# Early release of keys, cosines, half of x's low part and the gate block to weight loads, memory turned on chip, and the rotary behind the decay

**Profile.** How to read it: one execution, slowest core, us unless ns; L and a number is a source line. 1 busy time by engine, 2 the same in 40 slices (tenths; PEclk the granted TensorE clock), 3 DMA queues, 4 the chain that set the end, 5 groups by cost and what they waited for, 6 DMA issues and landing times.

```text
span 357.6 us, 4698 instructions; the slowest of 8 cores (336.1 to 357.6 us)
## 1 busy us (share of the span) xinstructions
PE 342.8 (96%) x1955; PEld 203.8 (57%) x1955; DVE 148.6 (42%) x313; ACT 109.9 (31%) x202; POOL 36.8 (10%) x26
## 2 busy tenths in 40 slices
PE   8989999995999999999899999999999999999996
PEld 7858676661776576688686352368745333333333
DVE  1739997799268792466663130001303000002003
ACT  3533526575237410665513011341031200005001
POOL 0105312223243030100000000000000000000000
PEclk9999999997699999999999989888887788888887
DMA  6999944763326649599999999999999999999000
GB/s 186 308 269 345 318 157 118 236 226 126 119 75 210 234 177 318 202 281 325 329 340 345 333 349 339 354 340 323 321 345 332 337 341 338 336 339 331 20 0 29
DMA packets 14069, 92.53 MB, mean 259 GB/s; under 512 B 1568, under 2 KB 2080, under 8 KB 4192
## 3 DMA queue, kind: packets, MB, share of 16 engines
q1 hardware_dynamic: 13680, 89.87, 75.5%
q0 software_dynamic: 368, 2.36, 2.2%
HBM read 91.96 MB, written 0.26 MB: 258 GB/s over the span
## 4 chain that ended last, share of the span: by engine, by line
PE 91%; DVE 4%; ACT 3%; issue 1%; DVEq 0%; ACTq 0%
PE banks L541 16%; PE banks L1028 10%; PE banks L512 8%; PE banks L514 7%; PE banks L513 7%; PE banks L1048 6%; PE banks L1033 4%; PE banks L652 3%; PE banks L980 2%; PE banks L964 2%; PE banks L1010 2%; PE banks L933 2%; PE banks L581 1%; PE banks L645 1%; PE banks L751 1%; PE banks L612 1%
## 5 line engine op out<-in xcount | busy, mean ns | idle before, releaser
L512 PE MATMUL banks<-xh,wlo 128*128 128x512 f32 x112 | 45.8, 409 | 1.1 <-ACT pads L1079 1.1
L514 PE MATMUL banks<-xh,whi 128*128 128x512 f32 x112 | 44.4, 396 | 0.0
L513 PE MATMUL banks<-xl,whi 128*128 128x512 f32 x112 | 44.4, 396 | 0.0
L1028 PE MATMUL banks<-slot,xnT 128*64 128x512 f32 x128 | 35.6, 708 | 0.0
L456 POOL TENSOR_TENSOR wlo<-slot,whi 128x1024 fp32r<-128x1024 f32 x11 | 27.5, 2500 | 55.0 <-ACT whi L1070 55.0
L512 PEld LDWEIGHTS banks<-xh,wlo 128*128 128x128 f32 x112 | 21.6, 192 | 7.4 <-issue 2.9
L541 PE MATMUL banks<-slot,xo 128*64 128x512 f32 x96 | 24.8, 643 | 0.0
L514 PEld LDWEIGHTS banks<-xh,whi 128*128 128x128 f32 x112 | 21.4, 191 | 4.7
L513 PEld LDWEIGHTS banks<-xl,whi 128*128 128x128 f32 x112 | 21.6, 193 | 4.2
L1048 PE MATMUL banks<-slot,hT 128*64 128x512 f32 x88 | 23.3, 699 | 0.0
L1739 DVE BATCH_NORM_STATS2 small<-banks 128x6 f32<-128x512 f32 x3 | 2.1, 699 | 50.6 <-PE banks L541 25.5
(11 more groups left out here) (330 smaller groups left out, 517.1 us busy)
## 6 DMA issues: line engine op xcount, KB each, us to landing
slot<-stream SPq DMA_DIRECT2D x48, 1024.0 KB, 13.9
slot<-ffn_main SPq DMA_DIRECT2D x16, 1024.0 KB, 17.5
slot<-ffn_down SPq DMA_DIRECT2D x11, 1024.0 KB, 20.3
slot<-ffn_rest SPq DMA_DIRECT2D x8, 768.0 KB, 13.8
slot<-stream SPq DMA_DIRECT2D x2, 512.0 KB, 7.1
xraw<-xT SPq DMA_DIRECT2D x2, 512.0 KB, 9.3
mT<-memT POOLq DMA_DIRECT2D x1, 1024.0 KB, 11.7
mN<-memN POOLq DMA_DIRECT2D x1, 1024.0 KB, 12.5
```

The lines of the kernel that those rows point to most:

```text
L512: mm(ps, lo[:, c], xh[:, k, :], start=k == 0, stop=False)
L513: mm(ps, hi[:, c], xl[:, k, :], start=False, stop=False)
L514: last = mm(ps, hi[:, c], xh[:, k, :], start=False, stop=k == KD - 1)
L1028: last = mm(pb[FF_BANK[i][b]][head(hf, T), :], x, w[:, 1024 * b + 512 * hf:1024 * b + 512 * hf + 512], start=k == 0, stop=k == KD - 1)
```

**Starting point.**

| | before |
|---|---|
| median of 3 runs | 361.99 us (361.89 to 362.2) |
| profiled execution's own time | 359.32 us |
| its span, slowest core (7) | 357.6 us |
| spans of the cores | 336.1 to 357.6 us, granted clock 0.985 to 0.903 |
| TensorE busy | 342.8 us, 96% |
| VectorE busy / ScalarE busy | 148.6 us, 42% / 109.9 us, 31% |
| DMA | 92.53 MB, mean 259 GB/s |

**Reference program.**

```python
def hybrid_mixer(x, ...):                      # D 1024, S 512, 4 heads of 128
    qkv, z, a, b, q_n, kv6, g_n, gate_a, gate_b = split(x @ w_in)
    qg, kg, vg = split(silu(causal_dwconv(qkv, conv_w)))      # 4 taps
    o_a = gated_delta_rule(l2norm(qg) * HD**-0.5, l2norm(kg), vg, g, sigmoid(b))   # chunks, decay
    y_a = (rmsnorm(o_a) * gdn_norm_w * silu(z)) @ w_up_gdn
    # q and keys are rotated (rope); compressed keys at every 16th position
    o_b = g0 * compressed_attn + g1 * selected_attn + g2 * window_attn
    y_b = o_b @ w_up_nsa
    return (sigmoid(gate_a) * y_a + sigmoid(gate_b) * y_b) @ w_mix_out

def memory_cross_attention(x, mem, wq, wk, wv, wo):            # mem: 256 x 1024, 4 heads of 256
    sc = (x @ wq) . (mem @ wk) * 256**-0.5
    return (softmax(sc) . (mem @ wv)) @ wo

x = layer_norm(ALPHA * x + hybrid_mixer(x))
x = layer_norm(ALPHA * x + memory_cross_attention(x))
x = layer_norm(ALPHA * x + (silu(x @ w_gate) * (x @ w_up)) @ w_down)   # d_ff 2816
```

**Modification.** Weight loads get other places: the key half of the convolved tensor (`kvT`), x's high and low first parts, the block that holds the decay, and the cosine and sine block are given to loads earlier. What is used of these later is copied first: the own chunk of the keys (`kown`), the cosines and sines of the own tokens and of the compressed positions. There are nineteen places in place of twenty. The transposed memory is no longer loaded; sixteen 128 x 128 turns on TensorE and four copies on VectorE make it from the other copy of memory, and two filler matmuls of the first norm go. Turned probabilities overwrite the probabilities. The first rotary of keys on VectorE stands behind the decay's subtractions in place of ahead of `key_rows(3)`.

```diff
@@ -40,6 +40,7 @@
 NORM_BANKS = ((2, 3), (4, 5), (2, 3))
+MT_BANK = (4, 6, 7, 1)
 NEG = -1.0e30
@@ -92,8 +93,8 @@
 NRING = 6
-FRESH = {("gb", 3): 6, ("mix", 3): 7, ("xq", 0): 8, ("xq", 1): 9, ("xq", 2): 10, ("xq", 3): 11, ("xk", 0): 12, ("xk", 1): 13,
-         ("xk", 2): 14, ("xk", 3): 15, ("xv", 0): 16, ("xv", 1): 17, ("ff", 10): 18, ("ff", 11): 19}
+FRESH = {("gb", 0): 6, ("gb", 3): 7, ("upa", 0): 8, ("upa", 1): 9, ("mix", 2): 10, ("mix", 3): 11, ("xk", 0): 12, ("xk", 1): 13,
+         ("xk", 2): 14, ("xk", 3): 15, ("xv", 0): 16, ("xv", 1): 17, ("ff", 11): 18}
 NSLOT = NRING + len(FRESH)
@@ -185,7 +186,6 @@
         Xodd = reg("Xodd", [P, H, R, T], GT)
-        decay_own = reg("decay_own", [P, H, T], 9.625)
         Zlast = reg("Zlast", [P, H, R, T], XT + 20)
@@ -208,12 +208,15 @@
         pn = reg("pn", [P, 4, S], AT + 8)
-        pT = reg("pT", [P, 2, R, 2 * P], AT + 16)
         vn = reg("vn", [P, 2, S], AT + 24)
...
         xown = reg("xown", [P, 512], AT + 32)
-        qraw, znraw = kdec[:, 0:3, 0:P], ktail[:, :, S - P:S]
+        qraw, znraw = kdec[:, 0:3, 0:P], reg("znraw", [P, 4, P], AT + 43.25)
+        decay_own, expq = ktail[:, :, S - P:S - T], ktail[:, :, S - T:S]
+        kown = reg("kown", [P, H, P], XT + 24)
+        own_cos, own_sin, cmp_cos, cmp_sin = (reg(f"turns{n}", [P, w], AT + 35.25 + at) for n, w, at in (
+            (0, T, 0), (1, T, 0.25), (2, N_CMP, 0.5), (3, N_CMP, 0.625)))
         qrT = reg("qrT", [P, H, T + 3], AT + 38)
@@ -232,7 +234,7 @@
         pcT = reg("pcT", [32, 2 * P], AT + 38)
-        w2s = reg("w2s", [P, 2, HD], XT + 24)
+        w2s = reg("w2s", [P, 2, HD], AT + 36)
         o_sq = reg("o_sq", [P, H, T], AT + 36)
@@ -244,7 +246,7 @@
         hT = reg("hT", [P, JF, 2, T], AT + 36)
-        mT = reg("mT", [P, KD, ML], GT)
+        mT = reg("mT", [P, KD, ML], XT + 16)
         mN = reg("mN", [P, 2, D], GT + 8)
@@ -255,8 +257,8 @@
-        SLOT_AT = [RT + 8 * n for n in range(NRING)] + [BT + 8, BT + 16, AT, BT, 9.25, GT + 32, GT + 16, GT + 24, XT + 8, XT + 16,
-                                                        AT + 8, AT + 16, GT, GT + 8]
+        SLOT_AT = [RT + 8 * n for n in range(NRING)] + [BT, BT + 8, AT, AT + 16, GT, 9.25, BT + 16, GT + 32, GT + 16, GT + 24,
+                                                        XT + 8, AT + 8, GT + 8]
         slots = [reg(f"slot{n}", [P, 2048], at) for n, at in enumerate(SLOT_AT)]
@@ -323,6 +325,7 @@
+        kown_done, mt_ps, mt_done = sem("kown_done"), sem("mt_ps"), sem("mt_done")
         turn_ps, turn_done = sem("turn_ps"), sem("turn_done")
@@ -410,32 +411,33 @@
             load(2)
+            loads(("q", 0), ("gb", 0))
+            sp.wait_ge(kk_ps, H)
+            sp.wait_ge(kown_done, 1)
+            loads(("gb", 0), ("gb", 3))
+            sp.wait_ge(v_tps, H)
+            loads(("gb", 3), ("upa", 0))
+            sp.wait_ge(win_ps, N_WIN)
+            loads(("upa", 0), ("mix", 0))
             sp.dma_start(w2s[:, :, :], w2).then_inc(own_loaded, 16)
-            loads(("q", 0), ("gb", 3))
-            sp.wait_ge(v_tps, H)
-            loads(("gb", 3), ("mix", 3))
+            loads(("mix", 0), ("mix", 2))
+            sp.wait_ge(z_ps, 2 * H)
+            sp.wait_ge(y_ps, 2 * H)
+            load(PLACE["mix", 2])
+            sp.wait_ge(rope_done, 5)
+            sp.wait_ge(win_roped, 2)
+            sp.wait_ge(ring_used, used("gb", 3))
+            loads(("mix", 3), ("xk", 0))
             sp.wait_ge(vs_ps, 2)
-            load(PLACE["mix", 3])
-            sp.wait_ge(win_ps, N_WIN)
-            load(PLACE["xq", 0])
-            sp.wait_ge(kq_ps, 1)
-            load(PLACE["xq", 1])
-            sp.wait_ge(qn_roped, 1)
-            sp.wait_ge(kc_done, 3)
-            sp.wait_ge(attn_done, 1)
-            load(PLACE["xq", 2])
+            load(PLACE["xk", 0])
             sp.wait_ge(wt_ps, H)
-            load(PLACE["xq", 3])
+            load(PLACE["xk", 1])
             sp.wait_ge(st_ps, R - 1)
-            load(PLACE["xk", 0])
+            load(PLACE["xk", 2])
             sp.wait_ge(v_ps, R)
-            loads(("xk", 1), ("xv", 0))
-            sp.wait_ge(pt_ps, 4)
-            load(PLACE["xv", 0])
+            loads(("xk", 3), ("xv", 1))
             sp.wait_ge(ob_ps, 1)
-            loads(("xv", 1), ("ff", 10))
-            sp.wait_ge(s_ps, 6)
-            load(PLACE["ff", 10])
+            loads(("xv", 1), ("ff", 11))
             sp.wait_ge(pm_ps, 4)
@@ -480,9 +482,6 @@
             pool.dma_start(xown[:, :], x_own).then_inc(xown_loaded, 16)
-            pool.wait_ge(z_ps, 2 * H)
-            pool.wait_ge(y_ps, 2 * H)
-            pool.dma_start(mT[:, :, :], memT).then_inc(mem_loaded, 16)
             pool.wait_ge(z_ps, H * len(LEVELS))
@@ -825,8 +824,9 @@
             pe.wait_ge(q_l2, 1)
+            pe.wait_ge(kown_done, 1)
             for h in range(H):
-                last = mm(pb[7][:, head(h, T)], kvT[:, h, chunk(R - 1)], qT[:, h, :], start=True, stop=True)
+                last = mm(pb[7][:, head(h, T)], kown[:, h, :], qT[:, h, :], start=True, stop=True)
             last.then_inc(kq_ps, 1)
@@ -867,7 +867,7 @@
                 for k in ks:
-                    last = mm(ob, vn[:, b, chunk(k)], pT[:, b, k, :], start=False, stop=(b, k) == (1, R - 1))
+                    last = mm(ob, vn[:, b, chunk(k)], pn[:, 2 * b:2 * b + 2, chunk(k)], start=False, stop=(b, k) == (1, R - 1))
                 return last
@@ -934,22 +934,37 @@
+            def turn_memory(n):
+
+                if n == 0:
+                    pe.wait_ge(mem_loaded, 16)
+                for k in range(2 * n, 2 * n + 2):
+                    for m in range(2):
+                        last = turn(pb[MT_BANK[n]][:, chunk(2 * (k % 2) + m)], mN[:, m, chunk(k)], ident)
+                last.then_inc(mt_ps, 1)
+
             def norm_turn(n, stat_bank, bank_pair):
...
                 norm_rows(n, 1)
-                if n < 3:
+                if n == 1:
+                    turn_memory(0)
+                if n == 2:
                     for _ in range(2):
                         mm(pb[bank_pair[0]][:, 0:256], ident, cst[:, 0:256], start=True, stop=True)
+                if n < 3:
                     turn_halves(bank_pair, xn, ln_done, n)
...
             halves(2, lambda k: xnT[:, k % 4, k // 4, :], "xq", 4, turned=TURN_N1)
+            turn_memory(1)
+            turn_memory(2)
             turn_halves((3, 0), xqH, halves_out, 1)
+            turn_memory(3)
@@ -984,11 +999,11 @@
                     wait_turned(TURN_Q, h)
+                pe.wait_ge(mt_done, (1, 1, 4, 4)[h])
                 half_load(4 + h, lambda k: xqT[:, k % 4, k // 4, :], "xk", h, h, h)
...
             pe.wait_ge(qkt_done, 2)
-            pe.wait_ge(mem_loaded, 32)
             mem_scores(0)
@@ -1256,8 +1271,7 @@
                 act.wait_ge(pt_ps, i + 1)
-                act.activation(pT[:, i // 2, :, chunk(i % 2)], pb[4 + i].rearrange("p (k q) -> p k q", k=R), ACT.Copy)\
-                   .then_inc(pt_done, 1)
+                act.activation(pn[:, i, :], pb[4 + i], ACT.Copy).then_inc(pt_done, 1)
@@ -1465,8 +1479,8 @@
             dve.wait_ge(rope_done, 1)
-            rope_keys(0)
             key_rows(3)
+            dve.tensor_copy(kown[:, :, :], kvT[:, 0:H, S - P:S]).then_inc(kown_done, 1)
             dve.wait_ge(ss_done, H)
@@ -1487,6 +1501,7 @@
                 last.then_inc(dmin_done, 1)
+            rope_keys(0)
@@ -1614,6 +1629,10 @@
+            ends = slice(CMP_LEN - 1, S, CMP_STRIDE)
+            dve.wait_ge(win_ps, N_WIN)
+            for to, of in ((own_cos, cosT[:, OWN:S]), (own_sin, sinX[:, OWN:S]), (cmp_cos, cosT[:, ends]), (cmp_sin, sinX[:, ends])):
+                dve.tensor_copy(to[:, :], of).then_inc(rope_done, 1)
             dve.wait_ge(own_turned, 1)
@@ -1654,7 +1673,8 @@
             dve.wait_ge(own_turned, 2)
-            rope(qnT[:, :, :], own_cos.unsqueeze(1).to_broadcast([P, H, T]),
+            dve.wait_ge(rope_done, 5)
+            rope(qnT[:, :, :], own_cos[:, :].unsqueeze(1).to_broadcast([P, H, T]),
                  lambda a, b: own_sin[a:b, :].unsqueeze(1).to_broadcast([b - a, H, T]), q_t2[:, :, :], qn_roped)
@@ -1672,9 +1692,8 @@
             dve.tensor_copy(vcmp[:, :], pb[6][0:32, 64:192]).then_inc(kc_done, 1)
-            ends = slice(CMP_LEN - 1, S, CMP_STRIDE)
             dve.wait_ge(kc_done, 1)
-            rope(kcmpT[:, 0:N_CMP], cosT[:, ends], lambda a, b: sinX[a:b, ends], kcmp_t[:, 0:N_CMP], kc_done)
+            rope(kcmpT[:, 0:N_CMP], cmp_cos[:, :], lambda a, b: cmp_sin[a:b, :], kcmp_t[:, 0:N_CMP], kc_done)
             dve.wait_ge(kq_ps, 1)
@@ -1756,7 +1775,9 @@
             norm(1, pb[7])
-
+            for n in range(4):
+                dve.wait_ge(mt_ps, n + 1)
+                dve.tensor_copy(mT[:, 2 * n:2 * n + 2, :].rearrange("p k m -> p (k m)"), pb[MT_BANK[n]]).then_inc(mt_done, 1)
```

(9 more changed lines are left out.)

**After the run.** The kernel now needs 1.1% less time.

The kernel with the change takes 358.59 us (median of 4 runs, 357.47 to 360.12), the kernel before 362.10 us (4 runs, 361.89 to 364.63): a ratio of 0.9886, 95% interval 0.9843 to 0.993, so 0.7% to 1.6% faster. The profiled execution took 357.47 us; its slowest core is core 3, with a span of 355.8 us, of which TensorE was busy 343.6 us (97%). The profiled execution before took 359.32 us, under all four that the median comes from, so the two profiles stand 1.85 us apart and the medians 3.5 us.

The account below looks back on a forecast made before the run. TensorE was taken to set the pace, with one long wait on the slowest core. From 362.0 us, 6.5 us for gap and clock came off and 1 us for memory turns was added: 356.5 us, range 353 to 360 us.

Parts of the forecast that it names:

- the rotary's place: Second broadcast of decay sums: idle 3.88 us behind head 3's key rows; moving the rotary behind the decay removes about 3.5 us.
- The size at its place: Around the second broadcast of decay sums: 3.5 us of gap plus 2.5 to 3.3 us of held clock, together about 6.5 us.
- The small copies are mostly idle time: On VectorE: the small copies take about 1 us, at times when it is mostly idle.
- The rotary fits its new place: VectorE's 6.86 us wait for key products: the whole rotary, some 4.8 us, fits, so nothing later should slip.
- Turns of memory cost 1 us: Sixteen turns take 1.8 us; about half hides where filler matmuls or waits for copies stood, leaving 1 us more.
- Early loads give nothing to the slowest core: Slowest core, where the change acts early: no TensorE wait is for a DMA, so earlier weights alone give nothing.
- the sum's end: Whole kernel: 6.5 us gained less 1 us added, 362.0 - 6.5 + 1 = 356.5 us.
- an earlier fall: Rival: TensorE falls to 0.81 clock some 45 us earlier, costing 8 to 9 us, about 364.5 us; slower: 0.07.

**Why the prediction was right, and where a term was off.**

The forecast was 356.5 us with 353 to 360; 358.59 us was measured, from 362.10 us before. The direction and the cause were right, the gain was 3.5 us in place of 5.5.

- *Main cause: the rotary's place.* Moving the first rotary of the keys behind the decay takes a wait of 3.9 us out of TensorE's way, and with it a stretch at half clock behind the wait. With only that line moved the cores are 4.3 to 5.8 us shorter than before in each class of clock; with it put back into the whole change, the cores whose clock falls to 0.81 are as long as before (357.6 against 357.7 us, 345.0 against 345.4 us). On the chip of the measurement it is such a core that sets the time, in every execution with figures by core.
- *The size at its place.* Said: 3.5 us of waiting and 2.5 to 3.3 us of clock, 6.5 us together. For the slowest core that was right. From the first decay sum to the first key product it took 17.4 us before; 14.1 to 14.2 us with the wait filled by matmuls that nobody reads, so that the clock held; and 10.8 to 10.9 us with only the rotary moved. So about 3.3 us were clock and 3.3 us waiting. But that core had lost nearly the most: the mean over the eight cores before was 15.8 us, of which the clock had 1.6.
- *The small copies are mostly idle time.* Wrong for one of them. VectorE's copy of the own keys (0.60 us) stands between the last key rows and the decay, in the chain that TensorE waits for: a wait for ScalarE's exponentials is 0.80 us where it is 0.42 without the copy, and the stretch takes 11.2 us at best, not 10.8. On 10 of 24 profiled cores of the kernels that have the copy and the moved rotary it took 12.8 us, because the clock fell to 0.50 after all; with the rotary moved alone it did on none of 16. No run took the copy out by itself. With it the slowest core gained 6.2 us in this stretch (17.4 to 11.2) and the mean core 4.0 us (15.8 to 11.8).
- *The rotary fits its new place.* Right: VectorE's wait for the key products went from 6.86 to 1.91 us, and the key products were not held up.
- *Turns of memory cost 1 us.* Too much. With the transposed memory loaded and no turns, a core with the same early times reached the down weights at the same 312.4 us, and TensorE waited 0.7 us for ScalarE's copies where the turns had stood. Over all cores that can be compared the turns cost 0.2 us in the mean and 0.5 us at most.
- *Early loads give nothing to the slowest core.* Right for the chip of the measurement: on none of the eight cores of the whole change did TensorE wait for the weights of the feed-forward part. From the first key product to the last products with the delta rule's state, too, all cores took the same 89.6 to 89.7 us, before, with the rotary alone and with the whole change. On a chip whose cores kept their clock the matmuls on the down weights waited 6.0 to 9.4 us for loads with the rotary alone and 0.9 to 3.9 us with the whole change, and the kernel took 341.41 us and 337.05 us.
- *The step that failed is the sum's end: that the 5.5 us would reach the last instruction.* In the two profiles the lead of the slowest core was 5.56 us up to the up-projections and 1.94 us at the key projection, since on cores 2 and 3 the clock fell to 0.81 near 195 us, where it had fallen near 219 us. On cores 6 and 7 it fell near 217 us (220 us before), and they ended at 352.2 us, against 355.5 and 357.6 us before: there most of the sum held. The prediction had named an earlier fall as the way to a slower kernel, with 8 to 9 us for 45 us; it came 24 us earlier and cost about 3.6 us (355.8 against 352.2 us).

How much of the missing 2.0 us in the medians this explains stays open. All five executions of the whole change with figures by core have a slowest pair at a mean clock of 0.901 to 0.906 and 355.5 to 358.4 us, in three of them beside pairs at 0.911 to 0.918 with 352.1 to 353.9 us, so the early fall was probably in each. But the kernel before may have had it too: its profiled execution, without it, took 359.32 us, the others 361.89 to 364.63 us, and on a second chip it took 362.92 us once, with a pair at 0.903 and 0.893, against 358.63 and 359.22 us. If both had it, the gain of 3.5 us is close to what the mean core gained at the rotary's place, 4.0 us, and the sum was too high because it took one core's loss for that of all. No run settles this.

Why cores 2 and 3 fell so early stays open too. A fall near 195 us was seen in one trace alone, and none of the experiments' profiles had one. The late falls don't help: they came at 272 to 276 us in the whole change, with the rotary alone and with the gap filled, at 277 to 279 us with the rotary put back and near 280 us before, but the work came earlier as well. Counted from the first matmul of the feed-forward part on the same core, they came 8 and 11 us later before, 8 to 12 in the whole change, 10 to 11 with the rotary alone, 6 to 11 with the gap filled and 9 to 12 with the rotary put back. So they tell neither for denser work of TensorE nor for the loads.

The Trainium skill, "TensorE: Matmul & The Clock Gate", section "Seeing it yourself", has a limiter that takes a whole die to 13/16 of the clock once three of its cores run dense matmuls. The 0.81 of the traces agrees with 13/16; that the die falls as a whole does not: cores 2 and 3 fell near 195 us, cores 0 and 1 of the same die near 275 us.

**What to carry to other kernels.**

When an engine off the critical path has a fixed order of work, look for a long idle time on it just behind the point where the critical engine waits for it, and move what nobody needs yet into that hole. Count the half-clock stretch behind the wait into the gain, core by core: here 1.6 us on the mean core and 3.4 us on the worst, on top of 3.3 us for the wait itself. Keep new small work out of the same chain: a copy of 0.60 us in it took 0.4 us back on every core. Where the clock is throttled on some cores only, the limit differs by core: the same change was worth 1.1% where throttled cores set the time and 2.4% where none did, because only full-clock cores waited for weights. And a time saved early can be lost again if the clock falls earlier, so follow the lead from mark to mark down the chain, and not only where the change acts; and before one profile is taken for the median, compare its own time with it.

**What the runs showed of the hardware.**

VectorE's products of two tensors in SBUF wait while GpSimd subtracts two tensors in SBUF. The rotary's multiplication by cosines took 2.72 us at 81.16 us before, while GpSimd subtracted until 83.33 us, and 0.69 us at 90.94 us after. The second rotary shows it too, on core 7 before, in the timelines of GpSimd and of VectorE:

```profile
126.43 2.41 POOL L456 TENSOR_TENSOR wlo<-slot,whi 128x1024 fp32r<-128x1024 f32 x1
```

```profile
126.85 2.53 DVE L1437 TENSOR_TENSOR rope_w<-nsaT,sinX 64x512 f32<-64x512 f32 x1
129.41 0.69 DVE L1438 TENSOR_TENSOR rope_w<-nsaT,sinX 64x512 f32<-64x512 f32 x1
```

The first ends 0.54 us after GpSimd does (129.38 against 128.84 us), and its twin takes 0.69 us. The Trainium skill, "SBUF — State Buffer", section "SBUF: two separate sides", says that a VectorE operation with two SBUF inputs and a GpSimd operation that reads SBUF take turns on a shared port; the trace agrees. The key rows of head 3, which read PSUM, took 0.55 us each beside GpSimd's subtraction after and without it before.

The clock of TensorE fell to its lower level, 1.2 GHz (a granted clock of 0.50), in or just behind a wait of 3.9 us on every core before, for 3 to 10 us, and on no core when idle matmuls filled the wait. A long wait is not needed: with waits of 0.5, 0.8 and 0.5 us within 5 us, in the kernels that have the copy of the own keys and the moved rotary, it fell on 10 of 24 cores, for 1.6 us of lost time, and with 0.5, 0.4 and 0.5 us, with the rotary moved alone, on none of 16. It fell to 0.50 again at the first norm, between 208 and 218 us, on all eight cores before; from the last products with the delta rule's state to the first turn of the cross-attention's queries, cores with only the rotary moved took 38.1 to 38.4 us with such a fall and 36.8 to 36.9 us without. Cores fall to 0.81 in pairs (0 with 1, 2 with 3, 4 with 5, 6 with 7), within 2 us of each other. With the whole change the DMA engines stood at a share of 0.34 from 240 to 260 us, because the next load waited 22.8 us for a place: the loads had run ahead, and every place was taken.
